# The first expert group gathers its tokens pair by pair, and two transposes move behind the first expert weights

**Profiler page.** One profiled execution on the slowest core, in us unless ns is written; L12 is line 12 of the kernel. 1 busy time (PEld: TensorE's weight loads), 2 busy tenths in 40 slices (PEclk: granted clock), 3 DMA queues, 4 the chain that ended last, 5 costly groups with the idle time before them and its releaser, 6 DMA issues.

```text
span 1578.1 us, 25624 instructions
## 1 busy us (share of the span) xinstructions
PE 1497.7 (95%) x10220; PEld 1163.4 (74%) x10220; DVE 577.8 (37%) x848; ACT 447.5 (28%) x562; POOL 225.3 (14%) x395
## 2 busy tenths in 40 slices
PE   5899999999999999999999999999999989989984
PEld 2479999999889989989989899995435335334432
DVE  2235444434533443334433345534122222222224
ACT  3243333334333333333333344432101101101102
POOL 0006999502300000000000002220000000000002
PEclk8799999999999999999999999999999999999997
DMA  9997445441387767777567777456799999999991
GB/s 379 410 409 278 168 169 178 175 159 58 115 336 279 271 227 268 298 272 290 227 248 296 280 277 308 169 178 276 300 421 421 421 422 422 422 422 421 421 422 69
DMA packets 74073, 456.87 MB, mean 290 GB/s; under 512 B 8944, under 2 KB 9328, under 8 KB 30112
## 3 DMA queue, kind: packets, MB, share of 16 engines
q1 hardware_dynamic: 73296, 454.67, 73.7%
q0 software_dynamic: 720, 1.41, 0.3%
HBM read 452.93 MB, written 3.12 MB: 289 GB/s over the span
## 4 chain that ended last, share of the span: by engine, by line
PE 81%; DMA 14%; DVE 2%; ACT 1%; issue 1%; DVEq 0%; SPq 0%; ACTq 0%
PE bank_g L1373 15%; PE bank_g L1375 14%; PE bank_g L1374 14%; PE bank_g L1706 9%; DMA dring<-in_w_down 6%; PE bank_y L1738 4%; DMA ring<-in_w_up 4%; PE bank_y L1373 4%; PE bank_y L1374 4%; PE bank_y L1375 4%; PE bank_y L1351 4%; PE bank_y L1343 1%; DMA ring<-in_w_ada 1%; DMA adaw<-in_w_ada 1%; PE bank_g L1650 1%; PE bank_y L1361 1%
## 5 line engine op out<-in xcount | busy, mean ns | idle before, releaser
L909 DVE TENSOR_TENSOR wl<-mixw,wh 128x1024 fp32r<-128x1024 f32 x221 | 282.7, 1282 | 425.0 <-ACT wh L688 419.0
L1373 PE MATMUL bank_g<-hh,wh 128*128 128x288 f32 x1280 | 383.4, 300 | 2.1 <-DVE hl L909 2.1
L1374 PE MATMUL bank_g<-hl,wh 128*128 128x288 f32 x1280 | 378.7, 296 | 0.0
L1375 PE MATMUL bank_g<-hh,wl 128*128 128x288 f32 x1280 | 377.3, 295 | 0.0
L688 ACT ACTIVATE wh<-mixw 128x1024 fp32r<-128x1024 f32 x221 | 233.6, 1058 | 334.1 <-PE bank_g L1375 215.9
L1373 PEld LDWEIGHTS bank_g<-hh,wh 128*128 128x128 f32 x1280 | 240.8, 188 | 26.4 <-issue 21.8
L1706 PE MATMUL bank_g<-ring,xg 128*64 128x512 f32 x1008 | 226.0, 596 | 18.2 <-DMA ring<-in_w_up 14.8
L1375 PEld LDWEIGHTS bank_g<-hh,wl 128*128 128x128 f32 x1280 | 242.0, 189 | 0.0
L1374 PEld LDWEIGHTS bank_g<-hl,wh 128*128 128x128 f32 x1280 | 241.3, 189 | 0.1
L1706 PEld LDWEIGHTS bank_g<-ring,xg 128*64 128x64 f32 x1008 | 74.5, 137 | 150.1 <-issue 147.5
L1738 PE MATMUL bank_y<-dring,hidT 128*64 128x512 f32 x512 | 112.5, 594 | 13.5 <-DVE x L909 9.3
(11 more groups left out here) (303 smaller groups left out, 2042.7 us busy)
## 6 DMA issues: line engine op xcount, KB each, us to landing
adaw<-in_w_ada SPq DMA_DIRECT2D x128, 512.0 KB, 6.1
ring<-in_w_up SPq DMA_DIRECT2D x64, 1024.0 KB, 22.4
dring<-in_w_down SPq DMA_DIRECT2D x64, 1024.0 KB, 22.7
ring<-in_w_gate SPq DMA_DIRECT2D x62, 1024.0 KB, 20.6
mixw<-in_w_gt SPq DMA_DIRECT2D x48, 1024.0 KB, 10.1
mixw<-in_w_mix SPq DMA_DIRECT2D x36, 1024.0 KB, 4.8
ring<-in_w_ada SPq DMA_DIRECT2D x24, 1024.0 KB, 18.0
brw<-in_w_br SPq DMA_DIRECT2D x16, 1536.0 KB, 10.2
```

The source lines that it names most:

```text
L909: return dve.tensor_tensor(out, a, b, op)
L1373: mm(out, wh[:, s, k, :], hi[:, first + k, :], start=start and k == 0, stop=False)
L1374: mm(out, wh[:, s, k, :], lo[:, first + k, :], start=False, stop=False)
L1375: last = mm(out, wl[:, s, k, :], hi[:, first + k, :], start=False, stop=stop and k == HALF - 1)
```

**Starting point.**

| | value |
|---|---|
| measured, median of 3 (lowest to highest) | 1581.72 us (1579.75 to 1584.51) |
| the profiled execution's own time | 1579.8 us |
| its span in the profile | 1578.1 us |
| PE, DVE, ACT busy | 95%, 37%, 28% |
| chain that ended last | PE 81%, DMA 14%, DVE 2%, ACT 1% |
| HBM read, over the span | 452.93 MB, 289 GB/s |

**Computes.**

```python
def hier_moe(h, w_rg, b_rg, w_re, b_re, w_gate, w_up, w_down):
    t = h.reshape(-1, D)
    grp_logits = (t @ w_rg + b_rg).astype(jnp.float32)
    grp_prob = jax.nn.softmax(grp_logits, axis=-1)
    _, gsel = lax.top_k(grp_logits, 1)
    ...
    top_v, top_i = lax.top_k(sel_logits, TOP_K)
    top_w = jax.nn.softmax(top_v, axis=-1) * gp
    ...
    a = jnp.einsum('nd,edf->enf', t, w_gate)
    b = jnp.einsum('nd,edf->enf', t, w_up)
    hid = jax.nn.silu(a) * b * combine.T.astype(t.dtype)[:, :, None]
    y = jnp.einsum('enf,efd->nd', hid, w_down)
```

**Modification.** In the first group, one-hot columns, sample rows and gathers are made for one pair at a time, 128 columns wide in place of 256. Pair 0 has them where the group's gathers stood. The quarters of pair 1 stand behind the second, third and fourth part of pair 0's down product and behind the first quarter of pair 1's gate and up product. The one-hot operation of pair 0 now comes before the remainder of transpose 1, and transposes 7 and 8 move from behind the rank products to behind the first quarter of pair 0's gate and up product. The first gather uses banks 5 and 6. Counting the rounds moves behind the combining weights. Later groups stay as they were, with other semaphore counts.

```diff
 BATCHES = 4
+PAIR0, PAIR1, BOTH = slice(0, 2 * CAP), slice(2 * CAP, EPG * CAP), slice(0, EPG * CAP)
...
@@ -848,31 +849,54 @@
-            for u in range(9):
+            for u in range(7):
                 take(u)
 
+            def save_rows3(count, src, cols):
+
+                act.wait_ge(oh3_done, count)
+                act.activation(oh3[:, cols], src, ACT.Copy).then_inc(oh3_ready, 1)
+
+            def save_gather(q, done, b, cols):
+
+                act.wait_ge(gath_done, done)
+                n = 2 * (cols.stop - cols.start)
+                act.activation(xg[:, 4 * q:4 * q + 2, cols], bank[b][:, 0:n].rearrange("p (a n) -> p a n", a=2), ACT.Copy)\
+                    .then_inc(xg_a, 1)
+
 
             def experts(i, first):
-                act.wait_ge(oh3_done, i + 1)
-                act.activation(oh3[:], bank[1][:, 0:EPG * CAP], ACT.Copy).then_inc(oh3_ready, 1)
-                for q in range(4):
-                    act.wait_ge(gath_done, i * 8 + (2 * q + 1) + 1)
-                    act.activation(xg[:, 4 * q:4 * q + 2, :], bank[7 if first and q == 0 else 2].rearrange("p (a n) -> p a n", a=2), ACT.Copy)\
-                        .then_inc(xg_a, 1)
-                    if first and q == 0:
-                        act.wait_ge(exp_in, 1)
-                        act.activation(rt[:, :, R_EXP:R_EXP + 8], rt[:, :, R_ARG:R_ARG + 8], ACT.Exp).then_inc(exp_ready, 1)
-                    if first and q == 1:
-                        for u in (9, 10, 11):
-                            take(u)
+                if first:
+                    save_rows3(1, bank[1][:, 0:2 * CAP], PAIR0)
+                    for q in range(4):
+                        save_gather(q, 2 * q + 2, 2 if q else 5, PAIR0)
+                        if q == 0:
+                            act.wait_ge(exp_in, 1)
+                            act.activation(rt[:, :, R_EXP:R_EXP + 8], rt[:, :, R_ARG:R_ARG + 8], ACT.Exp).then_inc(exp_ready, 1)
+                            for u in (7, 8):
+                                take(u)
+                        if q == 1:
+                            for u in (9, 10, 11):
+                                take(u)
+                    save_rows3(2, bank[6][:, 0:2 * CAP], PAIR1)
+                else:
+                    save_rows3(i + 2, bank[1][:, 0:EPG * CAP], BOTH)
+                    for q in range(4):
+                        save_gather(q, i * 8 + (2 * q + 10), 2, BOTH)
...
+                    if first and p == 1:
+                        for q in range(2, 4):
+                            save_gather(q, 2 * q + 10, 2, PAIR1)
...
                     act.activation(hidT[:], bank[2].rearrange("p (f c) -> p f c", f=FT), ACT.Copy).then_inc(hidt_ready, 1)
+                    if first and p == 0:
+                        for q in range(2):
+                            save_gather(q, 2 * q + 10, 2, PAIR1)
@@ -1160,32 +1184,33 @@
             chain.link(tt(col(R_ARG, NG), lg[:, :, 0:NG], wide(col(R_MAX), NG), ALU.subtract))
             tt(col(R_ARG + NG, NG), col(R_MAX2, NG), col(R_MAX + 1, NG), ALU.subtract).then_inc(exp_in, 1)
             rest(0)
-            rest(1)
             dve.wait_ge(mk_ready, 1)
 
             dve.wait_ge(rank_done, 1)
             chain.link(dve.scalar_tensor_tensor(rk[:, :, 0:NE], bank[1][:, 0:3 * NE].rearrange("p (t e) -> p t e", e=NE),
                                                 1.0, mk[:], ALU.add, ALU.mult))
             chain.link(dve.tensor_scalar(rk[:, :, 0:NE], rk[:, :, 0:NE], -1.0, None, ALU.add))
-            chain.link(dve.tensor_reduce(sc[:, 0, 8:8 + NE], bank[1][:, 64:64 + 3 * NE].rearrange(
-                "p (t e) -> p e t", e=NE), AX_X, ALU.add))
 
...
-            def one_hot(four):
-
-                tt(oh[:].rearrange("p t (e c) -> p t e c", e=EPG),
-                   iota[:].unsqueeze(1).unsqueeze(1).broadcast_to([P, 3, EPG, CAP]),
-                   rk[:, :, four].unsqueeze(3).broadcast_to([P, 3, EPG, CAP]), ALU.is_equal).then_inc(oh_ready, 1)
-
-            one_hot(slice(0, EPG))
-
-            dve.tensor_scalar(rk[:, :, NE:NE + EPG], rk[:, :, 0:EPG], -float(CAP), None, ALU.add)
+            def one_hot(which, cols):
+
+                n = (cols.stop - cols.start) // CAP
+                tt(oh[:, :, cols].rearrange("p t (e c) -> p t e c", e=n),
+                   iota[:].unsqueeze(1).unsqueeze(1).broadcast_to([P, 3, n, CAP]),
+                   rk[:, :, which].unsqueeze(3).broadcast_to([P, 3, n, CAP]), ALU.is_equal).then_inc(oh_ready, 1)
+
+            dve.tensor_reduce(sc[:, 0, 8:8 + NE], bank[1][:, 64:64 + 3 * NE].rearrange("p (t e) -> p e t", e=NE), AX_X, ALU.add)\
+                .then_inc(dch, 1)
+            one_hot(slice(0, 2), PAIR0)
+            chain.after()
+            rest(1)
             rest(2)
             rest(3)
             rest(4)
+            dve.tensor_scalar(rk[:, :, NE:NE + EPG], rk[:, :, 0:EPG], -float(CAP), None, ALU.add)
 
...
                 if first:
+                    save_gather(0, 3, 6, PAIR0)
                     for u in (5, 6):
                         rest(u)
-                    count_rounds()
                     combine()
                     rest(7)
                     rest(8)
+                    one_hot(slice(2, 4), PAIR1)
+                    count_rounds()
+                else:
+                    save_gather(0, i * 8 + 11, 3, BOTH)
                 for p in range(2):
...
                     for q in range(3):
-                        if p == 0:
-                            save_gather(q + 1)
+                        if idle:
+                            save_gather(q + 1, 2 * q + 5, 3, PAIR0)
+                        elif p == 0:
+                            save_gather(q + 1, i * 8 + (2 * q + 13), 3, BOTH)
+                        elif first and q == 0:
+                            save_gather(3, 17, 3, PAIR1)
...
@@ -1267,15 +1301,20 @@
+                    if idle:
+                        for q in range(2):
+                            save_gather(q, 2 * q + 11, 3, PAIR1)
...
+                    if idle:
+                        save_gather(2, 15, 3, PAIR1)
...
             mm(bank[1][:, 64:64 + 3 * NE], ones[:], marks, start=True, stop=True).then_inc(rank_done, 1)
-            turn((7, 8))
...
-            def gather(i, q, first):
-
...
-                else:
-                    pe.wait_ge(st_ready, i * 2 + 1)
-                    pe.wait_ge(ws_ready, i * 2 + 1)
+            def gather(i, q, cols, banks, third_count):
+
+                n = cols.stop - cols.start
+                first = cols is PAIR0
+
                 def to(d):
-                    return bank[((7, 4) if first and q == 0 else (2, 3))[d // 2]][:, 256 * (d % 2):256 * (d % 2) + 256], P * (4 * q + d)
+                    return bank[banks[d // 2]][:, n * (d % 2):n * (d % 2) + n], P * (4 * q + d)
...
                 for d in range(4):
                     out, f0 = to(d)
-                    if first and q == 0 and d == 2:
-                        piece_read(3)
                     for t_ in range(2):
-                        mm(out, thi[:, t_, f0:f0 + P], oh[:, t_, :], start=t_ == 0 and d % 2 == 0, stop=False)
-                        mm(out, tlo[:, t_, f0:f0 + P], oh[:, t_, :], start=False, stop=False)
+                        if first and d % 2 == 0:
+                            piece_read(3 * q + t_)
+                        mm(out, thi[:, t_, f0:f0 + P], oh[:, t_, cols], start=t_ == 0 and d % 2 == 0, stop=False)
+                        mm(out, tlo[:, t_, f0:f0 + P], oh[:, t_, cols], start=False, stop=False)
                 if q == 0:
-                    pe.wait_ge(oh3_ready, i + 1)
+                    pe.wait_ge(oh3_ready, third_count)
                 if first:
                     piece_read(3 * q + 2)
                 for d in range(4):
                     out, f0 = to(d)
-                    last = mm(out, third[:, f0:f0 + P], oh3[:], start=False, stop=d % 2 == 1)
+                    last = mm(out, third[:, f0:f0 + P], oh3[:, cols], start=False, stop=d % 2 == 1)
                     if d % 2 == 1:
                         last.then_inc(gath_done, 1)
+
+            def first_gather(q):
+
+                if q == 1:
+                    piece_read(6)
+                if q > 1:
+                    pe.wait_ge(xg_a, q)
+                    pe.wait_ge(xg_d, q)
+                gather(0, q, PAIR0, (2, 3) if q else (5, 6), 1)
+
+            def second_gather(q):
+
+                if q == 0:
+                    pe.wait_ge(st_ready, 2)
+                    pe.wait_ge(ws_ready, 2)
+                else:
+                    pe.wait_ge(xg_a, 4 + q)
+                    pe.wait_ge(xg_d, 4 + q)
+                gather(0, q, PAIR1, (2, 3), 2)
+
+            def group_gather(i, q):
+
+                if q:
+                    pe.wait_ge(xg_a, i * 4 + (4 + q))
+                    pe.wait_ge(xg_d, i * 4 + (4 + q))
+                else:
+                    pe.wait_ge(st_ready, i * 2 + 1)
```

(60 more changed lines are left out.)

**Forecast.** The weight ring waits for pair 0's tensor chain, so the end moves with pair 0's first freed down chunks. Pair 0's -0.6 us plus 0 to 0.5 us gave no measurable change: 1581.4 us, range 1577 to 1594.

**Effect.** Run time stayed within half a per cent, up by 0.32%.

The changed kernel is slower: 1587.17 us median against 1581.78 us (20 executions each), a ratio of 1.0032 with a 95% interval of 1.0024 to 1.0040. That is 5.4 us by the medians. The profiled execution of the change took 1590.79 us, its span is 1589.0 us.

What follows compares the result with a forecast made beforehand.

Steps and rivals of the forecast that it cites:

- The step that failed: Expert stage, behind the rank products: two transposes (2.05 us) hid VectorE's ranking, are only moved; standing openly, they take back 1.6 us.
- The sum for pair 0: Pair 0's tensor chain: first weight products 1.6 us earlier, second quarter as before, pair 0 ends about 0.6 us earlier.
- One term in it: Pair 0's gathers: a product of 128 columns takes 0.09 to 0.1 us, against about 0.12 us before.
- The stream loss: Weight stream beside pair 1's gathers, about 8 us of added tensor work: 0 to 0.5 us added to the sum.
- The reckoning: Pair 1's gathers between down parts: 2 MB freed in 3.5 + 2.0 us, transfers need 5.0; about 1 us lead covers it.
- The named danger: Rounded 128-column products cost 0.17 us or more; pair 0 5 us late, ring starved, about 1591 us; chance one in three.

**Why the prediction was wrong.**

It forecast no change (1581.4 us, range 1577 to 1594). The kernel became 0.32% slower, 1587.17 us: inside the range, but a slowdown clear of the noise where none was expected.

**The main cause is the tensor engine's clock.** Moving the two transposes away from behind the rank products left the engine idle for 1.30 us, after 1.21 us of idleness shortly before. The granted clock then fell to 0.50 (1.2 in place of 2.4 GHz) for about 10 us in both traces of the change. The gather's products took 0.21 us in place of 0.11, and the first quarter of the weight products 9.71 and 9.36 us in place of 7.09. With both holes filled by transposes that nobody reads, the clock stayed at 1.0 and the changed kernel took 1584.37 us against 1588.62 us unfilled on the same chip: 4.2 us come back (95% 2.2 to 6.1, by resampling the executions of both). Against the kernel before that is a ratio of 1.0012 (1.0002 to 1.0021) in place of 1.0038 (1.0026 to 1.0051). The two traced executions of the change (1590.79 and 1590.08 us) are slower than the medians of their runs. No trace shows whether the clock also fell in the fastest ones, which took 1583.65 us and more.

The Trainium skill, TensorE: Matmul & The Clock Gate, "What's actually happening", agrees in kind: it says that a monitor sets the array's clock by how busy the engine has been recently. The fall behind a stretch with 1.50 us of work in 4 us bears that out here.

**The step that failed** was the sentence that the two transposes hid the ranking on VectorE "and are only moved". They were priced as 2.05 us of work that goes from a covered place to an open one. That they also kept the engine busy was left out, and so was the clock altogether. The trace before could have raised the question: the engine already waited 1.20 us for the router's marks there, and the new wait for the one-hot columns follows only some 1.1 us of work later.

**The sum for pair 0 was right at full clock.** It had the first weight products of pair 0 start 1.6 us sooner, the second quarter level and the down product 0.6 us sooner. With the holes filled the trace has 1.4 us sooner, 0.3 us later and 0.5 us sooner. One term in it was off: a gather product of 128 columns was to take 0.09 to 0.1 us, and takes 0.11 against 0.12 for 256 columns. Half the columns are nearly as dear as all.

**The stream loss was mis-sized.** It was put at 0 to 0.5 us for the about 8 us of gathers added for pair 1. With the holes filled, pair 0's down product starts 0.5 us sooner than before, but the last weights land 1.5 us later: 2.0 us lost behind it. In the change a 10 us stretch ran at 380 in place of 423 GB/s, 1.0 us. Five more traces have pair 1's gathers added, and they lose 1.0 to 3.2 us in that place; two kernels with only the transposes moved lose nothing there (-0.4 and 0.0 us) and hold 423 and 428 GB/s. The reckoning had a gather and a part of the down product free 2 MB in 3.5 + 2.0 us; the trace has 3.6 + 2.4 us, and in the change's trace the loads came 6.0 us apart in place of 3.4. That the ring's slots come free later is the reading that fits. With the three gathers put behind the down product the kernel took 1584.78 us, no different, with a halt of 14.5 us between two loads; but in its trace the clock fell again for about 6.8 us behind them, so how much of the loss lies in the interleaving is not settled. The remainder of 1.9 us (0.3 to 3.3) in the measured ratio of the filled kernel fits the 2.0 us. The windows of the change's trace place only a part of its loss.

**The named danger did not happen.** The strongest way to a slower kernel was to be that 128-column products cost as much as products of 4-byte floats, 0.17 us or more. At full clock they took 0.11. They reached 0.21 us only while the clock was halved, and so did 256-column products of the kernel before with only the transposes moved. The chance of 0.35 for a slower kernel stood on that danger; that the kernel did become slower is no credit to it.

**Open:** with the transposes put back in their old place, but the rest of the change kept, the kernel took 1587.22 us (ratio 1.0024, 1.0008 to 1.0040), although the traced execution shows a full clock there. That execution took 1583.03 us; the twelve spread from 1580.94 to 1592.14 us, and the shorter ones have the higher mean clock. In this kernel the engine still stands idle 1.20 and 0.98 us. That its longer executions lost the clock in these holes, or elsewhere, is possible and not shown. Undoing the move alone is thus not shown to repair the change.

**What to carry to other kernels.**

Work that covers a wait of the tensor engine has two uses: it is done for free, and it can keep the clock up. Before moving such work away, add up the idle time that it leaves together with the holes nearby, and give a price to the next heavy product at half clock. The clock may fall in some executions only, so one trace at full clock does not clear a kernel. Splitting a product into halves by columns is worth checking for one product first: here 128 columns cost 0.11 us and 256 cost 0.12, so the split nearly doubled the gather's cost, and a ring of loads that is short of slots passed a part of that on to the end.

**What the runs showed of the hardware that was not expected.**

- Short holes were enough to halve the clock: 1.21 and 1.30 us with about 1.1 us of work between them. A hole of 1.20 us alone did not, in the trace before.
- The same hole does not always do it. Near 410 us, far ahead of the change, every trace has a hole of about 1.5 us. In four of the nine traces the clock fell behind it for about 7 us, in five it did not. The change's trace and that of the kernel with only the transposes moved have it at the same moment, behind the same work (first the hole; then windows with stretch and length, busy us and count of PE, PEld, DVE, ACT, POOL, the granted clock, DMA share and GB/s):

```profile
410.57 0.68 PE L1529 MATMUL bank_y<-wst,vtok 128*128 128x128 f32 x4 [1.48 <-issue]
...
408.00:412.00 4.00, 2.52 (x21) 2.12 (x18) 2.19 (x4) 2.37 (x3) 0.00 (x0) 1.00 0.00 0
413.00:419.00 6.00, 6.00 (x24) 5.42 (x24) 2.56 (x9) 0.00 (x0) 4.59 (x8) 0.50 0.00 0
```

```profile
410.57 0.68 PE L1492 MATMUL bank_y<-wst,vtok 128*128 128x128 f32 x4 [1.48 <-issue]
...
408.00:412.00 4.00, 2.52 (x21) 2.12 (x18) 2.19 (x4) 2.38 (x3) 0.00 (x0) 1.00 0.00 0
413.00:419.00 6.00, 6.00 (x43) 5.52 (x43) 2.76 (x10) 1.06 (x1) 4.56 (x8) 1.00 0.00 0
```

- The stretch at half clock was of different length: about 10.2 us in both traces of the change, 6.8 us with the transposes moved alone, 3.4 us with one hole filled. The engine was busy for most of it in all four (in the 6.8 us for 5.97).
- Rounded (fp32r) products of 128x128 weights with 128 columns started 0.11 us apart at full clock and 0.21 us at half clock; with 256 columns 0.12 and 0.21. The Trainium skill, TensorE: Matmul & The Clock Gate, "Wait — 56ns, not 53.3ns?", gives 55.6 and 106.7 ns for 128 columns; for this type the traces show twice that, and the measurement decides.
- The span ahead of the change varies too: the first transposes of the expert stage start anywhere from 1059.5 to 1065.4 us in the nine traces. The four with the fall near 410 us are the four latest (1063.3 us and later). So spans of single profiles compare only when counted from a common piece.
